# The steps of the four mixing stages ordered by tables, and x of the second half loaded chunk by chunk

**Profiler page.** One profiled execution on the slowest core, in us unless ns is written; L12 is line 12 of the kernel. 1 busy time (PEld: TensorE's weight loads), 2 busy tenths in 40 slices (PEclk: granted clock), 3 DMA queues, 4 the chain that ended last, 5 costly groups with the idle time before them and its releaser, 6 DMA issues.

```text
span 1557.2 us, 25635 instructions; the slowest of 8 cores (1541.4 to 1557.2 us)
## 1 busy us (share of the span) xinstructions
PE 1477.2 (95%) x8597; PEld 832.0 (53%) x8668; DVE 778.9 (50%) x1342; ACT 587.2 (38%) x1134; POOL 538.2 (35%) x719
## 2 busy tenths in 40 slices
PE   4879999999998999999999899999999799999996
PEld 1534444445465666666464344444556466666654
DVE  5883533424756456522486353341285644433276
ACT  4255543002256654211336544400223575431135
POOL 1625341325222444133431524123442063412415
PEclk9989999999998999999999999999999999999998
DMA  8469554454835545354664655444583545645823
GB/s 185 80 123 209 84 79 61 76 82 71 140 54 95 86 70 81 55 82 81 96 107 73 133 75 75 75 69 69 86 125 61 90 63 83 85 81 109 150 57 111
DMA packets 115710, 142.76 MB, mean 92 GB/s; under 512 B 50592, under 2 KB 57792, under 8 KB 115520
## 3 DMA queue, kind: packets, MB, share of 16 engines
q0 software_dynamic: 58256, 106.08, 45.7%
q1 hardware_dynamic: 57328, 35.04, 8.3%
HBM read 232.13 MB, written 16.95 MB: 160 GB/s over the span
## 4 chain that ended last, share of the span: by engine, by line
PE 84%; DVE 6%; issue 3%; DMA 3%; ACT 2%; SPq 0%; POOL 0%; DVEq 0%; ACTq 0%; POOLq 0%
PE pb L646 49%; PE pb L820 28%; PE pb L659 3%; PE pb L725 2%; DMA yd<-R 1%; DMA H<-xt 1%; DMA WS<-w_up 1%; DVE N L1053 1%; DVE RS L1264 1%; DVE H L1053 1%; PE pb L738 0%; DVE R L1053 0%; DVE R L1274 0%; DMA R<-yd 0%; DVE pb L1388 0%
## 5 line engine op out<-in xcount | busy, mean ns | idle before, releaser
L646 PE MATMUL pb<-N,WS 128*128 128x384 bf16 (+2 forms) x3556 | 633.6, 340 | 11.0 <-ACT R L997 4.0
L646 PEld LDWEIGHTS pb<-N,WS 128*128 128x128 bf16 x3584 | 353.9, 99 | 284.8 <-issue 32.5
L820 PE MATMUL pb<-R,WS 128*128 128x512 bf16 (+2 forms) x2444 | 432.7, 339 | 1.1
L820 PEld LDWEIGHTS pb<-R,WS 128*128 128x128 bf16 x2464 | 240.9, 98 | 191.9 <-issue 1.0
L1372 DVE TENSOR_SCALAR pb<-pb 128x512 f32<-128x512 f32 (+2 forms) x320 | 187.7, 595 | 241.9 <-PE pb L646 217.9
L913 ACT ACTIVATE SQ<-H 128x512 bf16<-128x512 f32 (+2 forms) x250 | 134.7, 540 | 356.1 <-DVE H L1382 327.4
L1029 ACT ACTIVATE R<-pb 128x512 bf16<-128x512 f32 (+2 forms) x320 | 162.8, 514 | 243.0 <-DVE pb L1372 242.4
L1381 DVE TENSOR_TENSOR pb<-pb,RS 128x512 f32<-128x512 f32 (+2 forms) x80 | 47.7, 596 | 288.1 <-PE pb L820 282.7
L1487 POOL TENSOR_TENSOR R<-R,SQ 128x384 f32<-128x384 f32 (+4 forms) x130 | 131.5, 1018 | 173.8 <-ACT SQ L913 167.4
L646 PE MATMUL pb<-R,WS 128*128 128x512 bf16 (+2 forms) x885 | 176.4, 354 | 1.6 <-DVE R L1053 0.9
L646 PEld LDWEIGHTS pb<-R,WS 128*128 128x128 bf16 x896 | 90.3, 101 | 79.5 <-issue 19.9
(11 more groups left out here) (179 smaller groups left out, 1234.6 us busy)
## 6 DMA issues: line engine op xcount, KB each, us to landing
WS<-w_up POOLq DMA_DIRECT2D x128, 256.0 KB, 3.8
WS<-w_down POOLq DMA_DIRECT2D x124, 256.0 KB, 4.7
WS<-w_in POOLq DMA_DIRECT2D x59, 256.0 KB, 4.9
WS<-w_out POOLq DMA_DIRECT2D x32, 256.0 KB, 4.9
WS<-w_pg POOLq DMA_DIRECT2D x24, 256.0 KB, 9.7
H<-xt SPq DMA_DIRECT2D x16, 256.0 KB, 13.7
yt<-H SPq DMA_DIRECT2D x16, 256.0 KB, 4.7
gd<-R SPq DMA_DIRECT2D x12, 256.0 KB, 9.9
```

Of the source, the lines that this page charges most:

```text
L646: ins = nc.tensor.matmul(pb[:, 0:cols], self.WS[self.wslot[i]][:, k0 + k, :], rhs(k), start=(at == 0), stop=(at == len(order) - 1))
L820: ins = nc.tensor.matmul(pb[:, 0:t.w], self.WS[self.wslot[i]][:, k, :], self.HID[:, kq * 8 + k, t.lo:t.lo + t.w], start=(kq == 0 and k == ...
```

**Starting point.**

| what | value |
| --- | --- |
| time, median of 3 runs | 1550.92 us (1548.87 to 1552.10) |
| profiled execution, its own time | 1558.29 us |
| span of the profiled execution, slowest core (core 6) | 1557.2 us |
| spans of the eight cores | 1541.4 to 1557.2 us |
| PE busy | 1477.2 us, 95% of the span |
| DVE busy | 778.9 us, 50% |
| ACT busy | 587.2 us, 38% |
| POOL busy | 538.2 us, 35% |
| share of PE in the chain that ended last | 84% |
| mean granted clock of core 6 | 0.974 |

**Task.**

```python
n = rms_norm(h, g_mix); z = n @ w_in
a_v, a_g, u_b, c_b, c_c, c_x = jnp.split(z, ...)
glu = a_v * jax.nn.sigmoid(a_g)
ya = causal_depthwise_conv(concat([st_a, glu]), conv_a_w) + conv_a_b      # width 31
out_a = jax.nn.silu(layer_norm(ya, ln_a_g, ln_a_b))
pooled = multiscale_pool(concat([st_p, u_b]), pos0)                       # means over 2/4/8/16, minus the token
out_b = einsum("btgc,gcd->btgd", pooled, pool_w) * pool_scale
out_c = c_b * causal_depthwise_conv(concat([st_c, c_c * c_x]), conv_c_w)  # width 3
h = h + concat([out_a, out_b, out_c]) @ w_out
h = h + jnp.square(jax.nn.relu(rms_norm(h, g_mlp) @ w_up)) @ w_down
h = h + sigmoid(rms_norm(h, g_ple) @ w_ple_gate) * (p_i @ w_ple_proj)
```

**Patch.** The functions that built the order of a mixing stage (first_front, first_channels, channels, mix_line) are gone. Three literal tables take their place: one for pass 0, one for passes 1 and 3, one for pass 2. A word is a step name, a chunk or group number and, where there is one, a tile (a, b, c); an apostrophe says that the step belongs to the pass before. The followers (sg, glu, us, cc, gx, yq, ysq, yadd, mixb, var, cent_s, rx, tap.phases) now have places of their own, so each engine's order is set apart from the others'. Since the order of the sample products changes, each of the three channel groups of the gated conv gets a buffer of its own (SMX) in place of one shared. The steps of the MLP stages, the set of instructions and their sizes stay. In pass 0 the transfers of x for the second half are no longer issued in one go but behind the other loads of that pass, three at each of the first eight chunks of the up projection.

```diff
--- before.py
+++ after.py
@@ -138,136 +138,64 @@
     return line
 
 
-def spaced(main, extra, every=1, start=0, group=1):
...
-def first_front(tiles):
...
+MIX_STEPS = {
+    0: """
+    win1 yadd0 raw0a ss'0a raw1a sq'0a sq'1a sq'2a sq'3a diag0 rx0a raw2a raw3a raw4a sq'4a rx1a sq'5a sq'6a rx2a rx3a
+    rx4a rx5a rx6a sq'7a sq'0b rx7a diag1 rx0b rx1b root'7a sq'1b sq'2b ss'1a raw5a ss'2a raw6a ss'3a ss'4a ss'5a raw7a
+    ss'6a ss'7a raw0b rx2b rx3b rx4b raw1b raw2b ss'0b ss'1b ss'2b ss'3b sq'3b xn'0a rx5b rawout0a sq'4b sq'5b raw3b raw4b
+    raw5b ss'4b rx6b rx7b xn'1a xn'2a xn'3a rawglu0a xn'4a xn'5a rawsg0a sq'6b sq'7b ss'5b root'7b raw6b raw7b ss'6b ss'7b
+    xn'6a xn'7a rawout0b rawsg0b xn'0b xn'1b rawglu0b xn'2b a1a sg1a sg2a xn'3b xn'4b xn'5b xn'6b xn'7b a2a u0a a1b diag2
+    glu1a glu2a glu1b diag3 a2b us0a sg1b sg2b glu2b diag4 cc0a cc0b yq0 yq1 gx0a yadd1 diag5 yq2 gx0b c0a conv0 conv1 u0b
+    c0b conv2 lnsum0 conv3 ysq0 us0b ysq1 ysq2 yadd2 yq3 ysq3 ysq4 yadd3 tap.phases0 wm1 yadd4 yq4 yq5 var0 conv4 conv5
+    c1a lnsum1 lnsum2 ysq5 cc1a cent0 lnsum3 lnsum4 lnsum5 stat0 tap.newest0 gx1a nrm0 c1b c2a cc1b silu0 c2b pool0a cb0a
+    pool0b cb0b cb1a cent1 tap.older0 wm0 gx1b keep0 gated0 nrm1 gx2a tap.oldest0 tap.phases1 cent2 tap.newest1 cc2a cbm0a
+    nrm2 tap.older1 gated1 tap.oldest1 cbm0b gx2b cbm1a tap.phases2 gated2 tap.older2 tap.oldest2 cb1b cb2a pool1a pool1b
+    cb2b mixb0a silu1 cc2b silu2 mixb0b tap.newest2 mixb1a mixb1b cbm1b cbm2a cbm2b yadd5 win0
+    """,
+    1: """
+    u1a us1a u1b us1b u1c us1c win1 a0a sg0a root'7b ss'7b a0b glu0a sg0b past0 glu0b nple'0a nple'1a nple'2a nple'3a
+    nple'4a a0c sg0c glu0c glu1a nple'5a glu1b glu1c a1a sg1a nple'6a nple'7a a1b u0a a1c sg1b nple'0b nple'1b nple'2b
+    sg1c nple'3b nple'4b wm1 nple'5b glu2a a2a us0a nple'6b a2b sg2a sg2b nple'7b u0b u0c sg2c glu2b glu2c win0 state0
+    ple'0a a2c us0b ple'0b us0c ple'1a ple'1b ple'2a ple'2b ple'3a ple'3b ple'4a ple'4b ple'5a ple'5b wm0 ple'6a ple'6b
+    ple'7a yq0 yq1 conv0 conv1 yadd0 yadd1 conv2 yq2 yadd2 conv3 yq3 yq4 ple'7b yq5 yadd3 conv4 ysq0 ysq1 ysq2 ysq3 ysq4
+    yadd4 conv5 lnsum0 lnsum1 ysq5 cc0a yadd5 lnsum2 c0a lnsum3 gx0a lnsum4 lnsum5 c0b c0c lnsum_s0 cent0 var0 gx0b stat0
+    cc0b cent_s0 nrm0 cent1 nrm1 gx0c cc0c stat_s0 cc1a gx1a c1a tap.phases0 cent2 gx1b gx1c gated0 tap.older0 c1b silu0
+    cc1b cc1c tap.newest0 tap.newest1 c1c nrm2 silu_s0 cb0a cb0b c2a cb0c tap.phases1 tap.oldest0 tap.older1 cbm0a cbm0b
+    tap.oldest1 gated1 cbm0c c2b cc2a silu1 silu2 cc2b gx2a cbm1a gated2 gx2b c2c cc2c gx2c tap.newest2 cb1a cb1b cb1c
+    pool_s0 cbm1b tap.phases2 cbm1c mixb0a mixb0b mixb0c tap.older2 pool0a pool0b pool0c pool1a mixb1a pool1b mixb1b cb2a
+    cb2b cb2c mixb1c gated_s0 tap.oldest2 cbm2a cbm2b cbm2c pool1c
+    """,
+    2: """
+    nple'0a glu0a u1a us1a u1b us1b win1 a0a ss'7c root'7c sg0a a0b sg0b glu0b past0 glu1a nple'1a a1a sg1a nple'2a
+    nple'3a a1b sg1b nple'4a nple'5a glu1b glu2a a2a sg2a nple'6a nple'7a a2b sg2b nple'0b nple'1b nple'2b nple'3b glu2b
+    u0a u0b nple'4b nple'5b win0 nple'6b nple'7b nple'0c nple'1c nple'2c nple'3c nple'4c nple'5c nple'6c nple'7c ple'0a
+    wm1 us0a ple'0b ple'0c us0b ple'1a ple'1b ple'1c wm0 ple'2a ple'2b ple'2c ple'3a ple'3b ple'3c ple'4a ple'4b ple'4c
+    ple'5a ple'5b ple'5c ple'6a ple'6b ple'6c yq0 ple'7a ple'7b conv0 yq1 ysq0 conv1 yadd0 yadd1 conv2 conv3 conv4 yq2
+    ysq1 ysq2 ple'7c yadd2 yq3 yq4 ysq3 ysq4 ysq5 cc0a yadd3 lnsum0 conv5 yadd4 c0a lnsum1 yq5 keep0 yadd5 c0b lnsum2
+    lnsum3 cc0b var0 lnsum4 stat0 lnsum5 cent0 gx0a nrm0 cent1 gx0b c1a cc1a silu0 cc1b tap.newest0 tap.phases0 cent2 nrm1
+    gated0 gx1a tap.older0 gx1b tap.oldest0 nrm2 silu1 cc2a cb0a cb0b cbm0a gx2a cbm0b tap.newest1 tap.phases1 gated1
+    tap.older1 c1b c2a silu2 tap.oldest1 cc2b gx2b cb1a cb1b gated2 tap.phases2 cbm1a tap.newest2 cbm1b tap.older2 pool0a
+    mixb0a c2b mixb0b cb2a pool0b pool1a mixb1a mixb1b tap.oldest2 cbm2a cbm2b pool1b cb2b
+    """,
+}
+
+
+def mix_order(n):
+
+
     out = []
...
+    for word in MIX_STEPS[0 if n == 0 else 2 - n % 2].split():
+        end = word[-1] if word[-1] in "abc" else ""
+        head = word[:-1] if end else word
+        name = head.rstrip("0123456789")
+        m, before = int(head[len(name):]), name.endswith("'")
+        what, _, kind = name.rstrip("'").partition(".")
+        if before and what in ("sq", "acc", "ss", "root", "xn"):
+            kind = "nx" if n == 0 else "ple"
+        k = n - 1 if before else n
+        tiles = tiles_of(k) if k >= 0 else SEG_TILES[0]
+        out.append((what, kind, k, m, tiles["abc".index(end)] if end else None))
     return out
...
-def first_channels(tiles):
...
-def channels(n, seg, tiles):
...
-def mix_line(n, held):
...
 
 
 def tail_line(held):
@@ -318,7 +246,7 @@
 
     out, held = [], []
     for n in range(LAST + 1):
-        out += mix_line(n, held)
+        out += mix_order(n)
         line = mlp_line(n)
         out += line.steps()
         held = line.tail
@@ -515,6 +443,7 @@
         self.TAS = small[:, 48:96].rearrange("p (a b) -> p a b", a=3)
         self.LNS = small[:, 128:160].rearrange("p (a b) -> p a b", a=2)
         self.SMT = small[:, 160:192].rearrange("p (a b) -> p a b", a=2)
+        self.SMX = [small[:, at:at + 16] for at in (96, 112, 176)]
         self.YSS = self.SQ[1][:, 384:432].rearrange("p (a b) -> p a b", a=3)
         self.GC = sb("GC", [128, NQ, 4], BF16)
         self.VC = sb("VC", [128, 3, 2], F32)
@@ -1245,7 +1174,7 @@
                 nc.vector.tensor_copy(self.STV[:, j, 0:2], v[:, 8:10, 127]).then_inc(*M.inc("stv", n, j))
             nc.vector.tensor_copy(v[:, 0:2, 1:128], v[:, 8:10, 0:127])
             if seg == 1:
-                nc.vector.tensor_scalar(self.SMT[:, 1, :], self.STV[:, j, 2:18], w2, None, op0=ALU.mult)
+                nc.vector.tensor_scalar(self.SMX[j], self.STV[:, j, 2:18], w2, None, op0=ALU.mult)
             nc.vector.tensor_copy(self.CST[:, 3:4], self.CST[:, 1:2]).then_inc(*M.inc("vs", n, j))
 
         def older_tap(n, l, seg, j, k):
@@ -1257,7 +1186,7 @@
             else:
                 dve.wait_ge("tap", n, j, 1)
             if seg == 1:
-                s = self.SMT[:, 1, :]
+                s = self.SMX[j]
                 dve.wait_ge("scc_in", n)
                 nc.vector.scalar_tensor_tensor(s, self.SCC[:, j, :, k], w, s, op0=ALU.mult, op1=ALU.add)
             acc = self.taps(n, j).rearrange("p (s m) -> p s m", s=8)
@@ -1270,7 +1199,7 @@
             dve.wait_ge("tap", n, j, 0)
             cb = psum("cb", n, j, t.idx)
             if t.samp:
-                nc.vector.tensor_tensor(self.MIX[:, 5 + j, 1024:1040], cb[:, t.wp:t.w], self.SMT[:, 1, :], op=ALU.mult)
+                nc.vector.tensor_tensor(self.MIX[:, 5 + j, 1024:1040], cb[:, t.wp:t.w], self.SMX[j], op=ALU.mult)
             nc.vector.tensor_tensor(self.MIX[:, 5 + j, t.lo:t.lo + t.wp], cb[:, 0:t.wp], self.taps(n, j)[:, t.lo:t.lo + t.wp], op=ALU.mult
                                     ).then_inc(*M.inc("mix_c", n, j, t.idx))
             if t is tiles_of(n)[-1]:
@@ -1607,8 +1536,6 @@
                 sp.wait_ge("mm", "cb", 0, 2, SEG_TILES[0][-1].idx)
                 sp.wait_ge("pld", 0, 0)
                 sp.wait_ge("mix_c", 0, 1, SEG_TILES[0][-1].idx)
-                for t in SEG_TILES[1]:
-                    load_x(t)
             if n == 1:
                 sp.wait_ge("mm", "pp", 0, 7, SEG_TILES[0][-1].idx)
                 nc.sync.dma_start(out=self.WT, in_=self.wt[1]).then_inc(*M.dma("wt_in", 1))
@@ -1624,6 +1551,9 @@
                 nc.sync.dma_start(out=self.nas[l], in_=self.sca[l][:, 1:30, :]).then_inc(*M.dma("shift_out"))
                 nc.sync.dma_start(out=self.nps[l], in_=self.spl[l][:, 1:15, :]).then_inc(*M.dma("shift_out"))
                 nc.sync.dma_start(out=self.ncs[l], in_=self.scc[l][:, 1:2, :]).then_inc(*M.dma("shift_out"))
+            for k, (t, c) in enumerate([(t, c) for t in SEG_TILES[1] for c in range(8)] if n == 0 else []):
+                sp.wait_ge("mm", "up", 0, k // 3, SEG_TILES[0][-1].idx)
+                load_x(t, [c])
             for what, kind, sn, m, t in STEPS:
                 if what in ("fo", "fop") and sn == n:
                     sp.wait_ge(*(("fo", kind, n, m, t.idx) if what == "fo" else ("fop", n, m, t.idx)))
```

More of the change, by code:

```diff
@@ L138, in mlp_line @@
     return line
-def spaced(main, extra, every=1, start=0, group=1):
[L143 to L149, removed]
-def first_front(tiles):
[L154 to L160, removed]
-    out = []
[L162 to L186, removed]
-    return out
```

**Forecast.** PE was taken to set the time over the whole span, waiting on DVE and ACT chains in the mixing stages' second part. Terms 7 + 2.5 + 1 = 10.5 us gave 1540.5 us, between 1526 and 1554.

**After the run.** The edit saved 1.7% of the run time.

| | before | after |
| --- | --- | --- |
| time, median of 6 runs | 1551.51 us | 1524.88 us |
| ratio to before, 95% interval | | 0.9828 (0.9811 to 0.9844) |
| spans of cores 0 to 3 in the profiled execution | 1541.4 to 1545.8 us | 1516.0 to 1523.3 us |
| spans of cores 4 to 7 | 1551.2 to 1557.2 us | 1507.5 to 1515.0 us |

The change made the kernel faster by 26.6 us (24.2 to 29.3 by the interval).

What follows compares the result with a forecast made beforehand.

Steps and rivals of the forecast that it cites:

- order and not work makes PE wait: Second part of the four mixing stages: DVE and ACT busy 48 to 66%, their queue order idles PE 30 us together.
- half of the 14.1 us of waits of the pool map: Mixing stages: moving sample pooling and window means earlier saves 7 us of the pool map's waits on DVE.
- 4.7 us put down to the window means: Pool map, twice, once in pass 0: waits for the window means, 4.7 us together, which the tables also move.
- reordering elsewhere and the clock would bring 1 us: Rest of the kernel: fewer gaps give 1 us for clock and reordering elsewhere, set against new stalls.
- spreading the loads of x saves 2.5 us: Up projection: its 2.5 us wait for weights, beside which the loads of x stood, goes away.
- 18 us of cost were read in four stretches: Second part of the mixing stages: PE at 0.88 to 0.94 of full clock, costing its busy time about 18 us.
- The strongest way to the other side: Each mixing stage: a step placed too early stalls 4 us, old gains lost, about 1565 us; slower by over 0.2%: 0.17.

**Why the prediction had the direction right and the size wrong.**

The main cause of the 26.6 us is the reordering of the mixing stages, for all engines together: it takes away idle time of PE, and the half clock that came behind the long waits. On core 1 the span fell by 22.5 us and idle time by 19.4 of them. Each part was timed alone. The new order of pass 0 gave 7.4 us (ratio 0.9952), the new orders of passes 1 to 3 gave 12.7 us (1534.7 and 1535.1 against 1547.6 us), the spread loads of x 3.9 us (1543.7 us, one run). Their sum is 24.0 us, nine tenths of the gain, which leaves little to an interplay of them. The first two are the reordering: 20 of the 24 us. By the medians over cores the mixing stages got 24 us shorter with these two (6.8, 5.7, 4.8 and 6.6 us in passes 0 to 3), some 13 us of it idle time and some 11 us PE's busy time at a higher clock.

Point by point:

- That order and not work makes PE wait in the second part of the mixing stages: right. No product was removed, and PE's idle time in the four mixing stages and the out stage of pass 0 fell from 62.3 to 42.9 us on core 1.
- That half of the 14.1 us of waits of the pool map (the product with pool_w) would go, as the core of the gain, because the sample pooling moved ahead: the size came out, the reason did not. In the full change these waits fell from 13.7 to 6.9 us on core 1. But with that one step moved alone the kernel took 0.9999 of its time before; the 4.7 us wait became 1.8 us for the pooling and 2.0 us for a bank (one of the PSUM buffers that hold PE's results) that DVE's gated products had yet to read. A wait names the semaphore that came last, and by these rows a queue of DVE that was late as a whole stood behind it. The other part of the term, 4.7 us put down to the window means, was a misread line too: the line named is the product C * x on DVE, whose projection's bank the pool map needed.
- That reordering elsewhere and the clock would bring 1 us, against new stalls: this is the step that failed most. The two reorderings, forecast at 7 + 1 = 8 us, measured 7.4 + 12.7 = 20.1 us. In passes 1 and 3 the new order of all engines shortens each stage by some 6 us (from 146 to 140 us), 3.0 to 3.9 of it idle time and the rest clock. In pass 2 it is 3 to 5 us, and in pass 0 up to the first out product some 7 us (113.3 to 106.5 us), where the waits of 2.6 and 2.0 us for normalised rows and of 2.8 us for a gated-conv copy were in the profile and were not counted. The forecast added only the waits that it could tie to a step it saw moving.
- That spreading the loads of x saves 2.5 us: right in its mechanism, mis-sized. The figure was read on core 6, the slowest of that execution; cores 0 to 3 waited 5.8 to 7.6 us for the same weights. With the loads alone spread, the wait went and the out stage of pass 0 fell from 36.2 to 29.5 us; the kernel's time fell by 3.9 us. In the stretch where they met, 114 to 151 us, core 1's DMA share was 0.98; in the kernel after it is 0.61. By the Trainium skill (DMA: Bandwidth & Descriptors, Issuing engines are not separate DMA queues) transfers issued from different engines run on the same 16 DMA engines and interleave; the case agrees, as x was issued on SyncE and w_up on GpSimd.
- The clock: 18 us of cost were read in four stretches, and at most 1 us was credited. In passes 1 and 3 the granted clock from the first convolution product to the first out product went from 0.94 (0.97 on some cores) to 1.00 with the new orders of passes 1 to 3, and PE's busy time fell by 2.6 to 2.7 us a pass. Over the span PE of core 5 after was busy 14.5 us less than PE of core 3 before. On core 1 it was only 3.2 us less: cores 0 to 3 of the kernel after were at 0.81 of the full clock for some 52 us, cores 4 to 7 never, so the slowest core kept little of this part. The forecast's 1 us stood for this and for the reordering elsewhere together.
- The strongest way to the other side, one new stall of 4 us in each stage: it did not come with the whole new orders, but it is real. With TensorE's order of passes 1 and 3 alone the kernel got slower by 10 us (1.0066), with waits of 1.2, 2.1 and 2.0 us ahead of the sums and projections; with the other engines' order alone nothing changed (1.0009), as the convolution then waited 2.1 us for a bank that DVE gave back later and the out products 2.8 us for data from DRAM. So the gain of passes 1 and 3 belongs to neither queue. It comes only when all queues move together.

What stays open: which of the moved steps (the last gate product, the LayerNorm sums, the gated products) carry the gain was not taken further than the split by engine, and pass 2's was not split at all. Nor is it shown why one die and not the other was at 0.81 of the clock.

**What to carry to other kernels.**

When engines with in-order queues feed each other through a small ring of PSUM banks, a wait in the profile names one step, but moving that step alone may give nothing: here 4.7 us turned into 1.8 + 2.0. Price a reordering by the whole idle time of the stage (8 us here, of which 3 to 4 went) and not by the named wait, and add what the half clock behind a long wait costs PE's busy time (here nearly 3 us more a stage). Move a step in all queues that handle it, or in none: here one queue alone gave 10 us of loss or nothing. Read a wait for a DMA on every core before sizing it, and look for bulk loads, not needed until later, that stand beside urgent ones.

**What the runs showed of the hardware.**

The same eight programs waited differently for the same transfer: 5.8 to 7.6 us on cores 0 to 3, 2.3 to 3.3 us on cores 4, 6 and 7 and under 0.7 us on core 5 in one execution of the kernel before, while the core with the longest span was among the latter. In the kernel with the sample pooling moved, one execution had 2.9 to 8.3 us on cores 0 to 3 and 5.5 to 6.7 us on cores 4 to 7, so this is not a trait of the die. The length of a DMA collision is a draw, and one core's row is one sample of it.

The lower clock is of two kinds in these traces. Half clock (0.50) came core by core: on core 1 of before it stood from 488.5 to 491.5 us, right behind a wait of 4.7 us, and in the stretch from 147.5 to 156.5 us, around and behind one of 7.6 us; core 1 was at it for 54 us in all before and for 22 us after. A clock of 0.81 came to the cores of one die at nearly the same times, and also with PE busy throughout (497 to 501 us of the kernel after: 0.81 to 0.82 on cores 0 to 3, 1.00 on cores 4 to 7). So a comparison of PE's busy time across two profiles has to be made on cores that were at 0.81 in neither.
